# Expert groups written out one after another, with the next group's gather inside this group's experts and the combining put off

**Profile.** The page is one execution under the profiler, slowest core; times in us unless marked ns, Lnnn a source line. Parts: engine busy times, 40 slices in busy tenths (PEclk is TensorE's granted clock), DMA queues, the critical chain, the costliest instruction groups (busy, mean ns, idle before and its releaser), DMA issues.

```text
span 2446.3 us, 41462 instructions
## 1 busy us (share of the span) xinstructions
PE 2079.1 (85%) x17088; PEld 1596.5 (65%) x17088; DVE 960.3 (39%) x1923; ACT 852.0 (35%) x1527; POOL 6.8 (0%) x16
## 2 busy tenths in 40 slices
PE   5999898888888789756565656999999989998998
PEld 4777764544444566634353544888889978888997
DVE  3245530303030554501010104556666654656665
ACT  3235321111111435311011103465454444745444
POOL 0000000000000000000000000000000000000000
PEclk9999999999999899888787887999999999999999
DMA  9667159898989722399999998523545545145440
GB/s 395 251 274 314 41 235 427 367 429 373 429 370 429 300 87 104 112 428 425 427 425 427 418 427 342 178 99 108 198 178 193 186 159 186 36 172 215 173 172 18
DMA packets 45571, 643.73 MB, mean 263 GB/s; under 512 B 5168, under 2 KB 5440, under 8 KB 6496
## 3 DMA queue, kind: packets, MB, share of 16 engines
q1 hardware_dynamic: 44352, 637.14, 64.2%
q0 software_dynamic: 1056, 4.23, 0.4%
HBM read 640.30 MB, written 1.05 MB: 262 GB/s over the span
## 4 chain that ended last, share of the span: by engine, by line
PE 67%; DMA 22%; DVE 6%; ACT 3%; issue 2%; SPq 0%; DVEq 0%; ACTq 0%
PE bank L770 63%; DMA ring<-in_stream 22%; PE bank L778 4%; DVE arena L1884 2%; DVE x L1886 1%; ACT arena L1386 1%; ACT weights_high L1386 0%; DVE tokens_low L1835 0%; ACT arena L1549 0%; DVE arena L2308 0%; DVE tokens_low L2200 0%; DVE arena L1973 0%; ACT arena L1418 0%; ACT arena L1407 0%; DVE weights_low L2200 0%
## 5 line engine op out<-in xcount | busy, mean ns | idle before, releaser
L770 PE MATMUL bank<-ring,arena 128*32 128x128 f32 (+3 forms) x7736 | 612.9, 377 | 186.8 <-DMA ring<-in_stream 179.2
L770 PEld LDWEIGHTS bank<-ring,arena 128*32 128x32 f32 (+1 forms) x7736 | 361.1, 133 | 397.9 <-DMA ring<-in_stream 176.1
L2200 DVE TENSOR_TENSOR weights_low<-ring,weights_high 128x1024 fp32r<-128x1024 f32 (+2 forms) x288 | 343.1, 1194 | 291.0 <-ACT weights_high L1386 289.2
L1386 ACT ACTIVATE arena<-bank 128x512 f32<-128x512 f32 (+7 forms) x455 | 203.4, 465 | 650.6 <-PE bank L778 369.9
L1386 ACT ACTIVATE weights_high<-ring 128x1024 fp32r<-128x1024 f32 (+2 forms) x288 | 297.4, 1035 | 343.6 <-PE bank L770 341.9
L770 PE MATMUL bank<-arena 128*128 128x64 f32 (+7 forms) x1324 | 255.8, 346 | 58.5 <-DVE arena L1973 36.5
L1986 DVE TENSOR_TENSOR arena<-arena,bank 128x256 f32<-128x256 f32 (+1 forms) x64 | 22.7, 354 | 704.7 <-PE bank L770 704.7
L770 PEld LDWEIGHTS bank<-arena 128*128 128x128 f32 (+2 forms) x1324 | 188.1, 207 | 97.7 <-issue 88.3
L770 PE MATMUL bank<-weights_high,tokens_high 128*128 128x512 f32 (+2 forms) x576 | 219.6, 381 | 6.9 <-DVE weights_low L2200 3.1
L770 PE MATMUL bank<-weights_low,tokens_high 128*128 128x512 f32 (+2 forms) x576 | 218.7, 380 | 0.0
L770 PE MATMUL bank<-weights_high,tokens_low 128*128 128x512 f32 (+2 forms) x576 | 218.4, 379 | 0.0
(11 more groups left out here) (189 smaller groups left out, 2327.9 us busy)
## 6 DMA issues: line engine op xcount, KB each, us to landing
ring<-in_stream SPq DMA_DIRECT2D x302, 2048.0 KB, 19.1
x<-in_x_in SPq DMA_DIRECT2D x1, 2048.0 KB, 9.8
arena<-in_od_pack POOLq DMA_DIRECT2D x1, 1024.0 KB, 11.7
arena<-in_gains POOLq DMA_DIRECT2D x2, 512.0 KB, 5.7
out<-arena SPq DMA_DIRECT2D x1, 1024.0 KB, 4.0
arena<-in_b_masks POOLq DMA_DIRECT2D x1, 896.0 KB, 11.3
arena<-in_ev_pack POOLq DMA_DIRECT2D x1, 582.0 KB, 10.8
arena<-in_ev_pack POOLq DMA_DIRECT2D x1, 512.0 KB, 10.1
```

The costliest lines, as they stand in the source:

```text
L770: ins = pe.matmul(o, lhsT, rhs, start=start, stop=stop)
L1386: ins = act.activation(o, i, ACT.Copy)
L2200: dve.tensor_tensor(dst, whole, high.bitcast(F32), ALU.subtract).then_inc(sig, 1)
```

**Starting point.**

| what | before |
|---|---|
| time, median of 3 runs | 2447.4 us (2447.26 to 2448.57) |
| span of the profiled execution | 2446.3 us |
| TensorE matmul busy | 2079.1 us, 85% |
| VectorE, ScalarE busy | 960.3 us (39%), 852.0 us (35%) |
| weight stream (ring<-in_stream) | 302 chunks of 2048 KB, median 19.1 us from issue to landing |
| chain that ended last, by engine | PE 67%, DMA 22%, DVE 6%, ACT 3% |

**Computes.**

```
aff    = softmax(h @ router_w, over experts)            # 256 x 16
tokens of expert e: the 32 largest of aff[:, e]
xin[e] = h[tokens of e]                                 # 32 x 1024
o[e]   = (silu(xin[e] @ w1[e]) * (xin[e] @ w3[e])) @ w2[e]   # w1, w3, w2: 1024 x 1024 each
x      = x + gate_row * (sum over e of aff-weighted o[e], scattered back to its tokens)
```

**Change tried.** The loop over groups is gone: a schedule, followed by all three engines, names the steps of all four groups. In it the next group's gather stands between the first and the second half of the last expert, and a group's combining stands after the first three chunks of the next group's first expert. VectorE makes the next group's one-hot matrices after expert 1. The gate row is multiplied in when an expert's output rows are taken out of PSUM, now by VectorE instead of ScalarE, so that combining is one addition for each result; layer 1 combines in pieces of 512 columns instead of 256. The four experts' rows of the weights' matrix are transposed and copied at once instead of one expert at a time. The waits on `x_moe` become waits on the PSUM banks of the last combining.

```diff
+def moe_schedule():
+
+    yield "gather", 0, None
+    for g in range(GROUPS):
+        for e in range(PER_GROUP):
+            yield "head", g, e
+            if e == 0:
+                if g:
+                    yield "comb", g - 1, None
+                yield "gate", g, None
+            yield "body", g, e
+            if e == PER_GROUP - 1 and g < GROUPS - 1:
+                yield "gather", g + 1, None
+            yield "down", g, e
+    yield "comb", GROUPS - 1, None
...
# TensorE
-                settle()
-                with pe.Fori(0, GROUPS) as i:
...
-                    settle()
-                    b.drained(moe, (PER_GROUP - 1, "gate"))
-                    b.drained(moe, (PER_GROUP - 1, "y"))
-                    pieces = 8 // tiles
-                    w = D // pieces
-                    for n in range(8):
-                        t, c = n // pieces, n % pieces
-                        b.vacant("comb" + L, n)
-                        mm(bank("comb" + L, n)[:, 0:w], moe_gtst[:, t * P:(t + 1) * P],
-                           moe_yst[:, t // TT, c * w:(c + 1) * w], True, True, fills("comb" + L, n))
+                def gate_turns(g):
+
+                    pe.wait_ge(sem("gated" + L), (g + 1) * tiles)
+                    b.vacant(moe, (g, "gate"))
+                    for t in range(tiles):
+                        turn(bank(moe, (g, "gate"))[:, t * P:(t + 1) * P], moe_gw[:, t, :],
+                             sig=fills(moe, (g, "gate")) if t == tiles - 1 else None)
+
+                def combine(g):
+
+                    b.drained(moe, (g, "gate"))
+                    b.drained(moe, (g, PER_GROUP - 1, "y"))
+                    for n in range(2 * tiles):
+                        t, c = n // 2, n % 2
+                        b.vacant("comb" + L, (g, n))
+                        mm(bank("comb" + L, (g, n))[:, :], moe_gtst[:, t * P:(t + 1) * P],
+                           moe_yst[:, t // TT, c * 512:(c + 1) * 512], True, True, fills("comb" + L, (g, n)))
...
+                for what, g, e in moe_schedule():
+                    if what == "gather":
+                        gather(g)
+                    elif what == "comb":
+                        combine(g)
+                    elif what == "gate":
+                        gate_turns(g)
+                    elif what == "head":
+                        hidden(g, e, "a0", 0)
+                        hidden(g, e, "b0", 1)
+                        hidden(g, e, "a1", 2)
+                    elif what == "body":
+                        turn_hidden(g, e, 0)
+                        hidden(g, e, "b1", 3)
...
# ScalarE
-                        for n in range(parts):
-                            for s in range(streams):
-                                last = n == parts - 1 and s == streams - 1
-                                at = n * rows + s * CAP
-                                copy(moe_yst[e * CAP:(e + 1) * CAP, s, n * yw:(n + 1) * yw],
-                                     bank(moe, (e, "y"))[at:at + CAP, 0:yw], frees(moe, (e, "y")) if last else None)
...
# VectorE
-                        add_gated("comb" + L, n, bc[:, t // TT if streams == 2 else 1, cols], X[:, t, cols], moe_tmp[:, n % 2], w,
-                                  sem("x_moe") if c == pieces - 1 else None)
-                    dve.wait_ge(sem("x_moe"), i * tiles + (X_MOE[layer] - GROUPS * tiles + tiles))
...
+                def gated_out(g, e):
+
+                    b.filled(moe, (g, e, "y"))
+                    rows_of = slice(e * CAP, (e + 1) * CAP)
+                    for n in range(parts):
+                        for s in range(streams):
+                            at, cols = n * rows + s * CAP, slice(n * yw, (n + 1) * yw)
+                            ins = dve.tensor_tensor(moe_yst[rows_of, s, cols], bank(moe, (g, e, "y"))[at:at + CAP, 0:yw],
+                                                    bc[rows_of, s if streams == 2 else 1, cols], ALU.mult)
+                    ins.then_inc(frees(moe, (g, e, "y")), 1)
+
+                def combined(g):
+
+                    for n in range(2 * tiles):
+                        t, c = n // 2, n % 2
+                        x = X[:, t, c * 512:(c + 1) * 512]
+                        b.filled("comb" + L, (g, n))
+                        if g:
+                            b.drained("comb" + L, (g - 1, n))
+                        dve.tensor_tensor(x, x, bank("comb" + L, (g, n))[:, :], ALU.add).then_inc(frees("comb" + L, (g, n)), 1)
+
+                one_hot(0)
+                for what, g, e in moe_schedule():
+                    if what == "gather":
+                        gathered(g)
+                    elif what == "comb":
+                        combined(g)
+                    elif what == "head":
+                        product(g, e, 0)
+                    elif what == "body":
+                        product(g, e, 1)
+                    elif what == "down":
+                        gated_out(g, e)
+                        if e == 1 and g < GROUPS - 1:
+                            one_hot(g + 1)
```

More of the change, by code:

```diff
@@ L72 @@
 N_FF = 8
-X_MOE = (GROUPS * 2 * TT, GROUPS * 3 * TT)
-MOE_STEPS, B2_STEPS = (4, 6), 52
+B2_STEPS = 52
 def steps_of(n, stages):
@@ L255, in _tickets @@
         stage("rank" + L, 1)
[L256 to L261, removed]
+        for what, g, e in moe_schedule():
+            if what == "gather":
+                stage("gather" + L, [(g, k) for k in range(KD)])
+            elif what == "gate":
+                stage("moe" + L, [(g, "gate")])
+            elif what == "comb":
+                stage("comb" + L, [(g, m) for m in range(2 * TT * streams)])
+            else:
+                stage("moe" + L, [(g, e, k) for k in (("a0", "b0", "a1") if what == "head" else ("t0", "b1") if what == "body" else ("y", "t1"))])
     first = n
@@ L307, in _chunks @@
     put("mix0", 2)
-    first = n
-    put("moe0", 6 * PER_GROUP)
-    repeated("moe0", first, GROUPS)
+    put("moe0", 6 * N_EXP)
     for c in ODZ_ORDER:
@@ L315, in _chunks @@
     put("mix1", 2)
-    first = n
-    put("moe1", 6 * PER_GROUP)
-    repeated("moe1", first, GROUPS)
+    put("moe1", 6 * N_EXP)
     first = n
@@ L565, in fills, with x_done @@
             return filled_sem[TICKET[name, key] % BANKS]
+        def x_done(eng, layer, t):
+            for c in range(2):
+                Banks(eng).drained(f"comb{layer}", (GROUPS - 1, 2 * t + c))
         class Steps:
@@ L649, in program @@
         moe_yst = region(MOE_YST, 2, D)
-        moe_tmp = region(MOE_TMP, 2, 512)
         mix_tmp = region(MIX_TMP, 2, 512)
@@ L747, in _ @@
             load(region(EV_WIN, windows), ev_pack[:, 0:windows], "ev_in2")
-            pool.wait_ge(sem("x_moe"), X_MOE[0])
+            x_done(pool, 0, 2 * TT - 1)
             load(region(OD_SHIFT, 4 * P + 3 * 512), od_pack, "od_in")
@@ L754, in _ @@
             load(final_g[0], gains[0], "fg_in")
-            pool.wait_ge(sem("x_moe"), X_MOE[1])
+            x_done(pool, 1, TT - 1)
             load(region(B2_MASK, 1792), b2_masks, "b2_in")
@@ L953, in experts, with gather @@
                 mm(o[:, ne:2 * ne], tri_le, mkT[:, ne:2 * ne], False, True, fills("rank" + L, 0))
-                settle()
-                with pe.Fori(0, GROUPS) as i:
-                    b.lap = i * LAP[moe]
-                    state["chunk_lap"] = i * CHUNK_LAP[moe]
-                    pe.wait_ge(sem("hot" + L), i * tiles + tiles)
+                width, yw = NCOL // parts, D // parts
+                def gather(g):
+                    pe.wait_ge(sem("hot" + L), (g + 1) * tiles)
                     for k in range(KD):
-                        b.vacant("gather" + L, k)
+                        b.vacant("gather" + L, (g, k))
                         for s in range(streams):
@@ L964, in experts @@
                                 tok = s * TT + t
-                                mm(bank("gather" + L, k)[:, s * P:(s + 1) * P], moe_xn[:, tok, k * P:(k + 1) * P], moe_oh[:, tok, :],
+                                mm(bank("gather" + L, (g, k))[:, s * P:(s + 1) * P], moe_xn[:, tok, k * P:(k + 1) * P], moe_oh[:, tok, :],
                                    t == 0, t == TT - 1,
-                                   fills("gather" + L, k) if (s, t) == (streams - 1, TT - 1) else None)
-                    pe.wait_ge(sem("gated" + L), i * tiles + tiles)
@@ L1039, in experts @@
-                b.lap = 0
-                state["chunk_lap"] = 0
+                                   fills("gather" + L, (g, k)) if (s, t) == (streams - 1, TT - 1) else None)
+                def gate_turns(g):
[4 more added lines that the diff above has]
+                             sig=fills(moe, (g, "gate")) if t == tiles - 1 else None)
@@ new lines, in combine, with hidden @@
+                def combine(g):
[6 more added lines that the diff above has]
+                           moe_yst[:, t // TT, c * 512:(c + 1) * 512], True, True, fills("comb" + L, (g, n)))
```

(122 more changed lines are left out.)

**Predicted.** The prediction took the experts to be bound by the weight stream, which stands still at layer 0's three boundaries. Its terms, 22.5 + 5.5 + 4.4 + 0.6 = 33 us saved, gave 2414 us, range 2407 to 2422.

**After the run.** The edit saved 1.1% of the run time.

| | before | after |
|---|---|---|
| time, median | 2448.0 us (2447.3 to 2452.2) | 2422.4 us (2420.0 to 2424.0) |
| ratio | | 0.989 (0.9878 to 0.9902) |
| span of the profiled execution | 2446.3 us | 2420.6 us |
| chunk of the stream, median from issue to landing | 19.1 us | 23.2 us |
| DMA in the chain that ended last | 22% | 30% |

The change saves 25.6 us. A group's last expert ends at about 435.7, 554.6 and 672.0 us.

A forecast was written before the change was run, and what follows sets the result against it.

The forecast's parts named there:

- What bounds the kernel: Experts of both layers: bound by the weight stream; layer 1's pause costs nothing, layer 0's stops the stream at three boundaries.
- The 22.5 us: Layer 0's three group boundaries: the standstills of about 7.5 us each should go, 3 x 7.5 = 22.5 us.
- ahead of the first expert: Putting the first gate transposes off: a few tenths more, entered as 0.6 us in the sum.
- How long the ring bears a pause: Layer 0: six slots hold 29.5 us of stream; TensorE releases nothing during the 27.1 us pause and 3.67 us before.
- What takes the standstill away: Layer 0's boundaries: gather and combining stand apart with chunks consumed between, so TensorE never lags a whole ring; 22.5 us.
- TensorE falling behind: Layer 0, slower rival: clock stays at 0.81, 108.9 us per group become 134, about 2463 us; chance of slower 0.02.
- The two ends: Last combining of each layer: halved VectorE passes save 5.5 us in layer 0 and 4.4 us in layer 1.

**Why the prediction was right about the standstill, gave the moves too much credit, and was 8 us too hopeful.**

The forecast was 2414 us with a range of 2407 to 2422; 2422.4 us were measured, at the range's upper end.

**What bounds the kernel: right.** The prediction held that the experts run at the rate of the weight stream, that in layer 1 the pause between two groups costs nothing, and that in layer 0 the stream stands still at each of three boundaries. Layer 1's experts took 456.3 us before (1030.6 to 1486.9) and 456.1 us after (1005.4 to 1461.5), though the same work was moved there too. The main cause of the measured gain is this: before, TensorE read no weights for 26.5 to 26.9 us between two groups of layer 0, and SyncE could issue no chunk for 31.0 us (682.99 to 714.00 at the third boundary). The ring ran full and the stream stood for 7.5 to 8.8 us at each of three boundaries, 24.9 us by the bytes missing; after the change it runs at 427 to 428 GB/s through all of them.

The 22.5 us that were forecast for this agree with what was measured in part by luck. At the end of layer 0's last expert the kernel after is 22.8 us ahead, but 1.5 us of that lie ahead of the first expert, and 21.3 us arise within the groups. The prediction's own terms give 125.3 - 118.1 = 7.2 us per boundary and 21.6 us for three, where it wrote 7.5 and 22.5.

By the Trainium skill, "DMA: Bandwidth & Descriptors", section "Where 436 GB/s comes from", the fabric's ceiling is 435 GB/s; the trace agrees, with 427 to 428 GB/s at a DMA share of 1.01, just below it. The same section has transfers between HBM and SBUF bound at about 358 GB/s by the HBM side; here this trace differs, with 427 to 428 GB/s of weights over stretches of 118 to 119 us.

**How long the ring bears a pause: wrong in the reasoning.** The prediction said that six slots hold 29.5 us of stream and that TensorE releases nothing during the pause of 27.1 us and the 3.67 us before it. By that the stream would have stood for 1.3 us and not 7.5; the 7.5 came from the measured rates, and the two were never brought to agree. The trace of the kernel before shows what was missing, at its third boundary. The group's last chunk had landed at 679.1 us. All six slots were in use again from 682.99 on, so a slot was released just before the pause, and the stream ran on until 707.1, for 28.0 us. But the matmuls on that last chunk take 3.65 us, the pause 26.9, and then the first chunk of the next group must be read before its slot is free: 4.3 us to the next issue, at 714.0. That is 34.9 us against 28.0. First bytes came 0.7 us later, and about 1 us more is missing in the rows while the stream picks up: 8.6 us in all. The 4.3 us behind the pause are the larger part of what the prediction left out. What a pause may last is therefore about 18 us: with pauses of 26.9, 21.7 and 18.8 us at the third boundary, made by three different kernels, the stream stood for 8.6, 3.2 and 1.2 us. Over all three boundaries of these kernels the difference is 15.8 to 19.1 us.

**What takes the standstill away: right in the outcome, wrong in the credit.** The prediction laid the 22.5 us to the gather and the combining standing apart among the experts. The runs show that other ways of shortening the pause bring most of it. With both put back between the groups, and of the change only the unrolled schedule, the early one-hot matrices, the single addition and the gather that doesn't wait for the additions left, the gain was 21.2 us of 25.6 (2427.4 us, from 2448.6). With the old loop kept and only the gate row applied at the copy of the output rows, it was 22.5 us (2426.1). The time of the whole program also holds what other stretches gain or lose. At the end of layer 0's last expert the lead over the kernel before is 22.8 us with the whole change, 22.6 with only the gather put back (25.3 over the whole program), 18.8 with only the combining put back (23.4), 18.0 with both put back, and 15.6 in the old loop with the gate row at the copy. So the two moves are worth 4.8 us there, and the gather's move next to nothing once the combining has been moved. The combining's move matters for more than its length: with it put back and the gather left two chunks ahead of it, the stream stood for 1.9 us at a pause of only 13.0 us.

**TensorE falling behind: rightly set aside.** The way to a slower kernel was that TensorE's 108.9 us a group become 134 us at a clock of 0.81. In the rows of the kernel after, the clock over whole groups of layer 0 is 0.99 to 1.00 and TensorE is busy for 105.8 of 119 us. The 0.81 stood over the pauses of the kernel before, in which TensorE did nothing for some 9 of 27 us; in the 98 us between them the clock was 1.00 before as well. The Trainium skill, "TensorE: Matmul & The Clock Gate", section "Part 1: The HAM clock gate (the "warmup" mystery)", has it that the gate's default is throttled and activity releases it; the trace agrees: in the first pause of the kernel before, behind 5.8 us without a matmul, the clock stood at 0.50 to 0.52 of full speed (1.2 GHz) from 447.5 to 452.5 us and was back at 1.00 behind that, while the gather's matmuls ran.

**The two ends: mis-sized.** The prediction took 5.5 us off behind layer 0's last expert and 4.4 us behind layer 1's, as if VectorE's passes alone filled that time. From the last matmul with weights to the last addition, layer 0 took 15.8 us before (808.7 to 824.5) and 12.5 us after (785.9 to 798.4), 3.3 us less; layer 1 took 9.6 us before (1486.9 to 1496.4) and 6.3 us after (1461.5 to 1467.8), again 3.3 us less. With half of VectorE's work gone, the matmuls of the combining are the slower of the two: the additions follow one another every 0.86 us in both layers, where one takes 0.69. The kernel after, behind layer 0's last expert, in the chain of waits and then on VectorE:

```profile
782.25 3.68 PE bank L788 x16
...
788.86 8.80 PE bank L788 x16
```
```profile
785.96 2.80 DVE L2019 TENSOR_TENSOR arena<-bank,arena 32x512 f32<-32x512 f32 x4 [9.34 <-PE bank L788]
790.38 0.69 DVE L2031 TENSOR_TENSOR x<-x,bank 128x512 f32<-128x512 f32 x1 [1.62 <-PE bank L788]
792.08 0.69 DVE L2031 TENSOR_TENSOR x<-x,bank 128x512 f32<-128x512 f32 x1 [1.02 <-PE bank L788]
```

Each addition waits for its matmul: eight of them in 8.80 us, at a granted clock of 0.79 to 0.92 after the idle time before them, where additions alone would take 5.5 us. Before, 16 passes of 0.69 us followed one another and hid the matmuls. In layer 0 the additions' time fell from 11.2 to 8.0 us; in layer 1 from 7.2 to 3.3 us, but the first of them came 0.6 us later behind the last matmul with weights.

**Time lost in code that didn't change: not foreseen.** This is the largest part of the miss: 5.2 us of the 7.3 by which the forecast sum of 33 us exceeds the 25.7 us between the two spans. In the stage after layer 0 the first 5 us of matmuls ran at a granted clock of 0.72 and 0.64 in the kernel after, and at 1.00 in the kernel before; the first 168 matmuls took 35.99 us instead of 34.41. It took 36.0 us in all four kernels that are written out, and 34.41 us in both that keep the loop. The second model's lap change shows the same split: the stretch without dense matmuls between its two layers, before, after, with the gather put back, and in the loop with the gate at the copy:

```profile
1969.20:1979.36 10.16, 3.83 (x17) 3.38 (x17) 7.16 (x14) 7.25 (x15) 0.00 (x0) 0.61 0.59 212
```
```profile
1940.90:1952.45 11.55, 3.94 (x17) 3.15 (x17) 7.12 (x13) 6.70 (x14) 0.00 (x0) 0.60 0.52 186
```
```profile
1941.00:1952.36 11.36, 3.94 (x17) 3.15 (x17) 7.15 (x13) 6.73 (x14) 0.00 (x0) 0.60 0.52 189
```
```profile
1945.70:1955.72 10.02, 3.60 (x18) 3.00 (x17) 7.32 (x14) 7.42 (x15) 0.00 (x0) 0.83 0.59 214
```

In all, from its first matmul to the end, the second model took 938.1 us before, 940.8 to 941.1 us in the four kernels that are written out, and 934.7 us in the loop with the gate at the copy, from the same source (the last in the fastest of that kernel's four executions, 2.7 us below their median). That these spans go with the form of the code ahead of them is shown by one execution of each; what makes them differ (where the instructions lie, or how the waits fall against the clock) was not tried and stays open.

The sum in full, measured against forecast: ahead of the first expert 1.5 us (0.6), within layer 0's groups 21.3 (22.5), behind layer 0 4.7 (5.5), in layer 1's experts 0.2 (nothing), behind layer 1 3.2 (4.4), and 5.2 lost (nothing): 1.5 + 21.3 + 4.7 + 0.2 + 3.2 - 5.2 = 25.7 us, where 33 had been forecast. The 4.7 us are counted up to the next stage's first matmul.

**What to carry to other kernels.**

Where a ring of buffers feeds an engine, compare the longest time between two issues with what the ring bears, and count in it the work on the last buffer before the pause and on the first one behind it. Measure the tolerance: pause less standstill, read at one boundary, gives it, and here it was about 18 us for a ring that nominally holds 29. A lone pause below it was free here, at 7.4 us; two interruptions with only two chunks between them were not, at 7.4 and 13.0 us. Then the simplest cut that brings the pause near the tolerance takes most of the gain: taking one multiplication out of VectorE's combining, in the old loop, brought 15.6 of the 22.8 us by the end of layer 0's experts. And when one engine's passes on a path are halved, ask which engine is the slower one then.

**What the runs showed of the hardware that had not been expected.**

- Most of the stream's standstill lies behind the pause and not in it: over the 26.9 us pause of the kernel before (682.8 to 709.7) it ran at 389 GB/s, and from 705 to 720 us at 184. It stopped at 707.1 and began again at 714.7.
- The combining's eight float32 products of 512 columns took 7.1 us at full clock, 8.80 us at the end of layer 0, and 10.07, 7.10 and 8.55 us at three boundaries of one kernel, behind the same 2.95 us without a matmul, with a granted clock of 0.74, 1.00 and 0.85 over the pause. A pause can cost more than its length, and not by the same amount each time.
- Unchanged source (the second model) took 934.7, 938.1 or 941 us, by the form of the code ahead of it, in one execution of each kernel. Differences of 3 us in 2420 are not to be laid to an edit unless the stretch in which they arise holds the edit.
